# Second layer's linears as single fp32 products on raw weights, and eight unused products in the softmax wait

### What does this kernel compute?

```python
for i in range(DEPTH):                      # DEPTH = 2
    h = rms_norm(x, norm_mix[i])
    if i % 2 == 0:
        o, state = retention(h, s0, pos, ret_w_in[0], ret_w_out[0])
    else:                                   # swa: q, k, v = split(h @ w_qkv)
        q = rope(rms_norm(q, q_norm), pos)
        k = rope(rms_norm(k, k_norm), pos)
        s = q @ k.T * 64 ** -0.5            # window of 128 keys
        p = sink_softmax(s, mask, sinks)
        o = (p @ v) @ w_o
    x = x + o
    a = relu(rms_norm(x, norm_ffn[i]) @ ffn_w_up[i])
    x = x + (a * a) @ ffn_w_down[i]
```

### Which lines change?

In the second layer, no weight is split any more: each weight block is multiplied once, as fp32, with unsplit activations, straight from where the DMA put it. Activations are scaled by ScalarE only (`h_qkv`, `h_up`, `act1`, `out1`), without low parts; results need no addition of two halves. ScalarE keeps and squares the queries straight from PSUM; in the up stage VectorE does the ReLU and the scaling in one instruction and ScalarE the square, and GpSimd no longer takes part. The 8 buffers of `whi` and `wlo`, unused after the first layer, become weight buffers, with 4 more in room that the unsplit activations leave: 29 instead of 17. The first `turn_probs` issues eight products of 256 columns into its own bank, whose result is overwritten, before it waits for the probabilities.

```diff
-RING_1 = 17
+SPARE = 4
+LATE = 13
+RING_1 = SPARE + RING + LATE + 2 * RING
+IDLE_PRODUCTS = 8
...
-                    if i >= RING_1 - RING:
-                        sp.wait_ge(w_lo, w - RING_1 + 1)
...
-                    elif RING <= w < W_UP1:
+                    if w < RING:
+                        pass
+                    elif w < W_SQ:
                         sp.wait_ge(w_lo, w - RING + 1)
+                    elif w < W_SQ + SPARE:
+                        sp.wait_ge(w_used, W_KV)
+                    elif w < W_SQ + SPARE + RING:
+                        sp.wait_ge(w_used, w - SPARE - RING + 1)
+                    elif w < W_UP1:
+                        sp.wait_ge(w_used, W_KV + (w - W_SO) // 2 + 1)
+                    elif w < W_UP1 + SPARE + RING:
+                        sp.wait_ge(w_used, w - W_UP1 + W_SQ + 1)
...
+                    else:
+                        sp.wait_ge(w_used, w - RING_1 + 1)
...
+            def last_input(half):
+                act.wait_ge(x_added, 5 + half)
+                for k in range(4 * half, 4 * half + 4):
+                    act.mul(h_up[:, k, :], x[:, k, OWN], gain(3, k)).then_inc(h_hi, 1)
...
-                act.copy(zlow[:, :, :], halves(("z", u))[1]).then_inc(z_low, 1)
+                act.copy(zq[:, u - 1, :, :], group(("z", u), N1)).then_inc(z_kept, 1)
...
-                    link(dve.tensor_tensor(part, with_low, part, ALU.add))
-                    settle()
-                    dve.tensor_tensor(part, with_high, part, ALU.add).then_inc(x_added, 1)
+                dve.tensor_tensor(part, group(("add", n), cols.stop - cols.start), part, ALU.add).then_inc(x_added, 1)
...
+                dve.scalar_tensor_tensor(out=rl_1[:, g % 2, :, :], in0=group(("up", 1, g), N1), scalar=0.0,
+                                         in1=spread(rst[:, OWN], MT, N1), op0=ALU.max, op1=ALU.mult
+                                         ).then_inc(up_read, 1)
...
-            def linear_both(stage, w0, count, source, ready=None, midst=None):
-
+            def linear_raw(stage, w0, count, source, ready=None, midst=None):
+
+                n = source(0).shape[-1]
...
+                    tile, landed, times = raw_tile(w)
                     if k % 2 == 0:
-                        pe.wait_ge(w_lo, w + 1)
+                        pe.wait_ge(landed, times)
...
-                        if k < count - 1:
-                            pe.matmul(out, high, source(k), start=(k == 0), stop=False)
-                            mm = pe.matmul(out[:, 0, :], low, source(k)[:, 0, :], start=False, stop=False)
...
+                        mm = pe.matmul(bank(stage, m)[:, 0:n], tile[:, k % 2, m * P:(m + 1) * P], source(k),
+                                       start=(k == 0), stop=(k == count - 1))
...
+                if p == 0:
+                    for i in range(IDLE_PRODUCTS):
+                        pe.matmul(bank(stage)[:, 0:2 * P], ones, cst[:, 0:2 * P], start=True, stop=True)
...
-            linear(("z", 0), W_KV, KD, hidden, hidden_ready(2), midst=(7, lambda: norm(2)))
-            linear_both(("z", 1), W_SQ, KD, own_hidden)
+            linear_raw(("z", 0), W_KV, KD, lambda k: h_qkv[:, k, :], lambda k: [(h_hi, 2 * KD + k + 1)],
+                       (7, lambda: norm(2)))
+            linear_raw(("z", 1), W_SQ, KD, lambda k: h_qkv[:, k, OWN])
```

More of the change, by code:

```diff
@@ L109, in trunk @@
         x = at("x", room(KD * TT), [P, KD, TOK])
-        hid = at("hid", room(2 * KD * TT), [P, KD, 2, TOK], F32R)
+        o_hid = room(2 * KD * TT)
+        hid = at("hid", o_hid, [P, KD, 2, TOK], F32R)
         hhi, hlo = hid[:, :, 0, :], hid[:, :, 1, :]
@@ L118, in trunk @@
         wraw = at("wraw", room(RING * 4096), [P, RING, 2, COLS])
-        whi = at("whi", room(RING * 4096), [P, RING, 2, COLS], F32R)
-        wlo = at("wlo", room(RING * 4096), [P, RING, 2, COLS], F32R)
+        o_whi, o_wlo = room(RING * 4096), room(RING * 4096)
+        whi = at("whi", o_whi, [P, RING, 2, COLS], F32R)
+        wlo = at("wlo", o_wlo, [P, RING, 2, COLS], F32R)
         hss = at("hss", room(4 * 64), [P, 64])
@@ L193, in trunk @@
         alo = at("alo", o_xc + KF * TT, [P, KF, TOK], F32R)
-        act1 = at("act1", o_xc, [P, KF, 2, N1], F32R)
-        low1 = at("low1", o_g + 2 * MT * N1 * 4, [P, MT, N1])
+        act1 = at("act1", o_xc, [P, KF, N1])
+        h_up = at("h_up", o_hid, [P, KD, N1])
+        h_qkv = at("h_qkv", o_hid, [P, KD, TOK])
         o = o_xc + 2 * KF * N1 * 4
@@ L206, in trunk @@
         pT = more("pT", [P, NPAIR, 2, 2, GR * P])
-        out1 = more("out1", [P, KD, 2, N1], F32R)
-        ohi, olo = out1[:, :, 0, :], out1[:, :, 1, :]
+        out1 = more("out1", [P, KD, N1])
+        o += KD * N1 * 4
         o_q1 = o
@@ L215, in trunk @@
         pTs = more("pTs", [P, 2, P])
-        zlow = more("zlow", [P, GR, N1])
+        o += GR * N1 * 4
         amask = more("amask", [P, 3, P])
@@ L220, in trunk @@
         o_raw1 = [o_xc + 2 * KF * N1 * 4 + i * 4096 for i in range(6)]
-        o_raw1 += [o_q1 + i * 4096 for i in range(RING_1 - RING - 6)]
+        o_raw1 += [o_q1 + i * 4096 for i in range(LATE - 6)]
         assert o_raw1[-1] + 4096 <= o_kt + RH * KT_HEAD
-        wraw1 = [at(f"wraw1_{i}", offset, [P, 2, COLS]) for i, offset in enumerate(o_raw1)]
+        late = [at(f"late{i}", offset, [P, 2, COLS]) for i, offset in enumerate(o_raw1)]
+        spare = [at(f"spare{i}", o_xc + KF * N1 * 4 + i * 4096, [P, 2, COLS]) for i in range(SPARE)]
+        over = [at(f"over{i}", (o_whi, o_wlo)[i % 2] + i // 2 * 4096, [P, 2, COLS]) for i in range(2 * RING)]
         zkv = at("zkv", o_kr, [P, MT, TOK])
@@ L258, in trunk @@
         xt_in = [sem(f"xt_in{t}") for t in range(HB)]
-        w_in1 = hx_in + xs_in + [sem("w_in_last")]
-        landed_before = [16] * (2 * HB) + [0]
+        spare_in = [sem(f"spare_in{i}") for i in range(SPARE)]
+        late_in = hx_in + xs_in + [sem("late_in_last")]
+        over_in = x_in + [mats_in, first_in, tab_in, htab_in]
+        slots = [(spare[i][:, :, :], spare_in[i], 0) for i in range(SPARE)]
+        slots += [(wraw[:, i, :, :], w_in[i], 16 * (W_SQ // RING)) for i in range(RING)]
+        slots += [(late[i][:, :, :], late_in[i], 16 if i < 2 * HB else 0) for i in range(LATE)]
+        slots += [(over[i][:, :, :], over_in[i], 16) for i in range(2 * RING)]
         ret_in, att_in = sem("ret_in"), sem("att_in")
@@ L282, in trunk @@
             "gate_read", "silu_done", "og_ready", "og_hi", "og_lo"))
[L284 to L288, removed]
+        x_added, up_read, up_sq, a_hi, a_lo = (sem(s) for s in ("x_added", "up_read", "up_sq", "a_hi", "a_lo"))
+        z_read, z_sq, z_kept, hn_done, hn_root, sw_read, turned = (sem(s) for s in (
+            "z_read", "z_sq", "z_kept", "hn_done", "hn_root", "sw_read", "turned"))
         tk_done, tk_kept, s_done, sc_read, m_ready, e_done, es_done, p_ready = (sem(s) for s in (
             "tk_done", "tk_kept", "s_done", "sc_read", "m_ready", "e_done", "es_done", "p_ready"))
-        pt_done, pv_done, o1_hi, o1_lo = (sem(s) for s in ("pt_done", "pv_done", "o1_hi", "o1_lo"))
+        pt_done, pv_done, o1_kept = (sem(s) for s in ("pt_done", "pv_done", "o1_kept"))
         ssr_done, sc_prev, rq_done, rs2_done = sem("ssr_done"), sem("sc_prev"), sem("rq_done"), sem("rs2_done")
@@ L296, in trunk @@
             "qs_zero", "qs_done", "kc_done", "ssc_done", "ssc_read", "sm_ready", "se_done", "sp_ready"))
-        spt_done, spt_kept, so_done, so_hi, so_lo = (sem(s) for s in (
-            "spt_done", "spt_kept", "so_done", "so_hi", "so_lo"))
+        spt_done, spt_kept, so_done, so_kept = (sem(s) for s in ("spt_done", "spt_kept", "so_done", "so_kept"))
         c_out, y_out = sem("c_out"), sem("y_out")
@@ L387, in trunk @@
         prob_tiles(0)
-        tiles(("pv", 0), [(o1_lo, 1)])
+        tiles(("pv", 0), [(o1_kept, 1)])
         tiles("spt", [(spt_kept, 2)])
-        tiles("so", [(so_lo, 2)])
+        tiles("so", [(so_kept, 2)])
         place[0] -= 1
@@ L393, in trunk @@
         prob_tiles(1)
-        tiles(("pv", 1), [(o1_lo, 2)])
+        tiles(("pv", 1), [(o1_kept, 2)])
         place[0] -= 3
@@ L420, in raw_tile @@
         def raw_tile(w):
+            if w < W_SQ:
+                return wraw[:, w % RING, :, :], w_in[w % RING], 16 * (w // RING + 1)
             if w < W_UP1:
[L423 to L428, removed]
+                i = w - W_SQ if w < W_SO else w - W_SO + SPARE + RING + LATE
+                turns = 1
+            else:
+                i = (w - W_UP1) % RING_1
+                turns = (w - W_UP1) // RING_1 + (1 if SPARE + RING <= i < SPARE + RING + LATE else 2)
+            tile, landed, before_it = slots[i]
+            return tile, landed, before_it + 16 * turns
         block = ctx.enter_context(nc.Block())
@@ L435, in load @@
                 for w in range(a, b):
-                    i = w - W_UP1
-                    if i >= RING_1 - RING:
-                        sp.wait_ge(w_lo, w - RING_1 + 1)
```

(121 more changed lines are left out.)

93 lines of the change are left out of this document (34 added, 59 removed).

### What does the profiler show before the change?

How to read it: one execution, slowest core, us unless ns; L and a number is a source line. 1 busy time by engine, 2 the same in 40 slices (tenths; PEclk the granted TensorE clock), 3 DMA queues, 4 the chain that set the end, 5 groups by cost and what they waited for, 6 DMA issues and landing times.

```text
span 838.5 us, 13767 instructions; the slowest of 8 cores (835.3 to 838.5 us)
## 1 busy us (share of the span) xinstructions
PE 817.2 (97%) x5884; PEld 761.4 (91%) x5884; DVE 506.4 (60%) x604; ACT 364.4 (43%) x493; POOL 70.2 (8%) x79
## 2 busy tenths in 40 slices
PE   8999999999999999999999999999999969999996
PEld 7888997979797998889899999999999849999996
DVE  4897842313131685757656656644547887987773
ACT  5644512212121332343444444443434475777651
POOL 0001000000010002211100211100000010233000
PEclk9999999999999999999999999999999979999998
DMA  8924222020216452434455766565555328999920
GB/s 267 337 81 135 71 81 76 26 76 26 76 44 215 132 158 95 137 115 149 128 173 171 213 202 185 181 191 191 179 182 175 135 75 249 341 324 341 324 94 13
DMA packets 38045, 133.38 MB, mean 159 GB/s; under 512 B 4408, under 2 KB 5440, under 8 KB 37984
## 3 DMA queue, kind: packets, MB, share of 16 engines
q1 hardware_dynamic: 34176, 119.85, 44.8%
q0 software_dynamic: 3376, 12.08, 4.3%
q10 hardware_dynamic: 432, 0.57, 0.3%
HBM read 127.48 MB, written 5.26 MB: 158 GB/s over the span
## 4 chain that ended last, share of the span: by engine, by line
PE 89%; DVE 5%; ACT 2%; DMA 2%; issue 1%; SPq 1%; POOL 0%; ACTq 0%; DVEq 0%
PE ps L1371 21%; PE ps L1373 21%; PE ps L1372 21%; PE ps L1419 10%; PE ps L1420 4%; DVE wlo L860 2%; PE ps L1572 2%; DMA xc_raw<-in_hist_xT 2%; PE ps L1587 1%; ACT whi L590 1%; PE ps L1524 1%; PE ps L1525 1%; PE ps L1573 1%; PE ps L1423 1%; PE ps L1683 1%
## 5 line engine op out<-in xcount | busy, mean ns | idle before, releaser
L860 DVE TENSOR_TENSOR wlo<-wraw,whi 128x1024 fp32r<-128x1024 f32 x211 | 259.6, 1251 | 182.1 <-ACT whi L590 181.3
L590 ACT CAST whi<-wraw 128x1024 fp32r<-128x1024 f32 x211 | 218.2, 1048 | 227.0 <-PE ps L1373 125.4
L1371 PE MATMUL ps<-hid,whi 128*128 128x260 f32 x544 | 155.9, 287 | 2.4 <-DVE wlo L902 2.2
L1372 PE MATMUL ps<-hid,whi 128*128 128x260 f32 x544 | 153.8, 283 | 0.0
L1373 PE MATMUL ps<-hid,wlo 128*128 128x260 f32 x544 | 153.7, 283 | 0.0
L1371 PEld LDWEIGHTS ps<-hid,whi 128*128 128x128 f32 x544 | 102.9, 189 | 3.4 <-DVE wlo L902 2.6
L1372 PEld LDWEIGHTS ps<-hid,whi 128*128 128x128 f32 x544 | 103.3, 190 | 0.2
L1373 PEld LDWEIGHTS ps<-hid,wlo 128*128 128x128 f32 x544 | 103.0, 189 | 0.0
L1373 PE MATMUL ps<-ahi,wlo 128*128 128x260 f32 x256 | 72.3, 282 | 0.0
L1371 PE MATMUL ps<-ahi,whi 128*128 128x260 f32 x256 | 72.3, 282 | 0.0
L1372 PE MATMUL ps<-alo,whi 128*128 128x260 f32 x256 | 72.2, 282 | 0.0
(11 more groups left out here) (302 smaller groups left out, 1639.9 us busy)
## 6 DMA issues: line engine op xcount, KB each, us to landing
wraw<-in_weights SPq DMA_DIRECT2D x211, 512.0 KB, 5.6
xc_raw<-in_hist_xT SPq DMA_DIRECT2D x6, 512.0 KB, 17.7
xstage<-in_hist_x SPq DMA_DIRECT2D x6, 512.0 KB, 17.9
xc_raw<-in_hist_x POOLq DMA_DIRECT2D x6, 512.0 KB, 3.6
ss<-in_state_in POOLq DMA_DIRECT2D x4, 512.0 KB, 5.9
out_state_p<-s POOLq DMA_DIRECT2D x4, 512.0 KB, 3.3
out_state_s<-ss POOLq DMA_DIRECT2D x4, 512.0 KB, 3.7
x<-in_xT SPq DMA_DIRECT2D x4, 260.0 KB, 7.9
```

The costliest lines, as they stand in the source:

```text
L590: act.copy(whi[:, w % RING, :, :], tile).then_inc(w_hi, 1)
L860: dve.tensor_tensor(wlo[:, w % RING, :, :], raw_tile(w)[0], f32(whi[:, w % RING, :, :]), ALU.subtract).then_inc(w_lo, 1)
L1371: pe.matmul(out, one[0], two[0], start=first, stop=False)
L1372: pe.matmul(out, one[0], two[1], start=False, stop=False)
```

### How long did it take before?

| what | value |
|---|---|
| median of 3 runs | 842.34 us (841.18 to 844.1) |
| profiled execution | 840.34 us, span 838.5 us |
| TensorE busy | 817.2 us (97%) |
| VectorE busy | 506.4 us (60%) |
| ScalarE busy | 364.4 us (43%) |
| splits of weights: `wlo` on VectorE, `whi` on ScalarE | 211 x 1251 ns, 211 x 1048 ns |
| `linear_both`, up (hid) and down (act): 264 columns, 132 columns | 335 ns, 223 ns each |

### Did it help?

The kernel now needs 0.63% more time.

The changed kernel took 847.33 us (median of 6 runs), the kernel before 842.14 us beside it: ratio 1.0063, interval 1.0043 to 1.0083. It is 0.6% slower, where 833 us and faster had been forecast. The profiled execution took 845.93 us, its slowest core, core 2, 844.1 us.

The account below looks back on a forecast made before the run. TensorE was taken to set the pace of the second layer. The terms -5 + 2.5 - 3.4 - 2.5 - 0.7 gave about -9 us, so 833 us, range 828.5 to 838.5; faster 0.88, same 0.06, slower 0.06.

Parts of the forecast that it names:

- a plain fp32 product with 132 columns takes 0.225 us: Second-layer linears except keys and values: 0.225 us replaces 0.232 us a block, about 5 us less over 640 blocks.
- The loss at keys and values: Keys and values: one fp32 product of about 0.44 us replaces three taking 0.36 us; 32 blocks lose 2.5 us.
- The way to the other side: The 132-column fp32 product does not hide its weight load: 0.25 us, costing 11.5 us, kernel about 850 us; slower overall 0.06.
- The unused products: Eight products in the softmax wait keep the clock up: 2.4 us gained there, about 1 us in the first output products.
- No wait for weights: Second layer: weights used raw from 29 buffers, loaded earlier, so no new wait for them was expected.
- The short waits for split weights: Output, up and down: short TensorE waits for weight parts go without splits, about 2.5 us gained.
- One addition instead of two: End of the kernel: the last addition is one instruction instead of two, 0.7 us gained.

### Why was the prediction wrong: the sum was made at full clock, and the clock was not full?

Forecast were 833 us and 9 us gained; measured were 847.33 us against 842.14. The main cause of the measured outcome is TensorE's granted clock: in that measurement it fell to 0.81, between its two levels of 1.2 and 2.4 GHz, for some 15 us at a time in the stages with the new products, and the up stage (the first half of the last MLP) took 66.2 us (711.74 to 777.94) where the same program, run again unaltered with a clock of 1.00 there, took 58.05 us (708.67 to 766.72) and 831.98 us in all (ratio to the kernel before 0.9896, 0.9863 to 0.9928). The kernel before had the full clock in that stage.

The time from mark to mark on the slowest core of the three profiled executions, in us:

| stretch | before | changed, clock falling | changed, clock full |
|---|---|---|---|
| up to the first product of keys and values | 633.8 | 635.8 | 635.2 |
| keys and values | 12.3 | 16.6 | 14.9 |
| queries, up to the scores | 19.7 | 19.2 | 18.3 |
| scores, up to the transposes of the probabilities | 13.6 | 13.5 | 13.5 |
| transposes, attention, output | 29.6 | 26.6 | 26.8 |
| up | 60.8 | 66.2 | 58.1 |
| down | 61.0 | 58.9 | 57.9 |
| from the last product to the end | 7.8 | 7.3 | 5.5 |
| span | 838.5 | 844.1 | 830.1 |

Of the 14.0 us between the last two columns 8.2 are in up, 1.7 in keys and values, 1.0 in down and 0.9 in the queries, all with stretches of 0.81 to 0.87; 1.8 us are in the end behind the last product, and 0.6 us ahead of the second layer, which differs as much between cores.

- **That a plain fp32 product with 132 columns takes 0.225 us was right at full clock and wrong as a forecast.** 104 of them took 23.40 us at full clock, 0.225 us each, and 26.89 us in the up stage of the measured execution, 0.259 us each. The step that failed is one that the prediction took without a reason: that the new products, which make up most of the second layer, would be granted the clock that the old ones had. The rows read for the estimate all stood at 1.00, and no term of the sum had a price for a lower clock.
- **The loss at keys and values**, where one product with 260 columns replaces three rounded ones, was forecast as 2.5 us. At full clock it is 2.6 us (12.3 to 14.9); the measured execution lost 4.3 us, the rest being the clock (0.83 from 642 to 650 us).
- **The way to the other side** was named as a weight load that the product does not hide, 0.25 us a product and 850 us in all. The direction came true and the mechanism did not: at a clock of 1.00 the product takes 0.225 us. That 847.33 lies near 850 is chance.
- **The unused products** were to keep the clock up behind the softmax wait, for 3.4 us. The mechanism came true, and the term was mis-sized. Behind the wait the clock was 1.00 with them, where a run without them had 0.50, as the kernel before had (680 to 684 us). But the first group of products of probabilities and values, forecast to go from 4.33 to 1.95 us, takes 3.04 us at full clock and 3.48 us without them; why it is not 1.95 is not shown. And on five of the eight cores the clock fell to 0.50 a little later, around the first output products (on the slowest core 2.85 us for 8, against 1.90 us without the unused products). From the scores to up the slowest core took 40.4 us with them and 40.1 us without, the eight cores 39.9 and 40.8 us in the mean, in one execution of each; so on the slowest core the 3.4 us are not there.
- **Waits and the end.** No wait for weights came up, as forecast. The short waits for split weights, forecast as 2.5 us, were smaller: in the kernel before, the trace puts 1.2 us of TensorE's idle time over output, up and down to them. Up and down together went from 121.8 to 115.9 us at full clock, which holds both the cheaper products and these waits. One addition instead of two shows as forecast: one instruction of 0.71 us stands behind the last product where two stood.

So at full clock the total was met, -9 us forecast and -8.3 measured, in part by luck. On the slowest cores keys and values lost 2.6 us, queries gained 1.4, the stretch from the scores to up 2.8, and up and down 5.9. Of the 2.2 us gained at the end 1.5 are a store that ended sooner after its issue (4.8 us against 6.3), and the second layer began 1.4 us later; neither was forecast, and they offset each other.

What the runs leave open is why the clock fell in the first measurement. In its trace the 0.81 stands mostly in stretches where fp32 products run beside weight loads of about 300 GB/s or more, with returns to 1.00 of some 5 us under the same work, and it was 1.00 from 784 us on, soon before the loads ended. It also stood once in the first layer, in the products on split weights (cores 2 and 3, 518 to 530 us, loads of 174 to 178 GB/s), which the change leaves as they were and which had 1.00 in the trace of the kernel before. So neither fp32 products nor full loads are needed for it, and a state of the chip in that measurement, rather than the new products alone, is a cause that no run rules out. Nor is the condition sufficient: in the later runs, on two chips, the same products beside the same loads had 1.00, also with loads added to the down stage (311 GB/s), and with ScalarE and VectorE kept busy (41 and 40 of 54 us). Leaving out the loads or putting zeros into the last MLP changed nothing there, because there was no fall to take away. Whether the loads, or the zeros that the ReLU leaves in down, ended the falls at 784 us could not be separated.

The Trainium skill, "TensorE: Matmul & The Clock Gate", Part 1, names a limit on peak current that sets a die to 13/16 of its clock, 81.2%, a third state beside the two levels. The trace agrees on the level, 0.81, but not on the whole die: from 518 to 530 us cores 2 and 3 had 0.81 and 0.82, cores 0 and 1 of the same die 1.00. By that page of the Trainium skill the state is held while the load lasts; here the clock was 1.00 from 742 to 746 us between two falls, with the same products and loads (332 GB/s). In both the measurement decides.

### What carries over to other kernels?

A sum made from rows at full clock holds only at full clock. When a change puts other products in place of the old ones, put "0.81 of the clock for the stages that change" beside the sum as a way to the other side (here 14 us against a gain of 9). After a change read the granted clock stage by stage before any wait: the up stage here was busy throughout and 5 us slower than before, with no wait to explain it. And measure more than once, on more than one chip, before keeping a gain of 1%: the same program was 0.6% slower and 1.0% faster than the kernel that it replaces.

### What was not expected of the hardware?

The granted clock took a third value, 0.81, in falls of about 15 us on core 2 (705 to 720, 726 to 741, 748 to 762, 769 to 784 us) with returns to 1.00 of 4 to 5 us between, while TensorE, loads and waits were the same in both. The cores did not always fall together: from 742 to 746 us cores 2 and 3 had 1.00 and cores 4 and 5 0.81, and in the first layer only cores 2 and 3 fell. And two measurements of one program differ in it so far that the sign of the comparison turns: 847.33 us against 842.14, and 831.98 us against 840.29, while the kernel before is within 0.3% in both.
